# Rotary-angle work moved between two projection passes, and the query rotation moved behind the key/value projection, in a two-block transformer kernel

## What was changed

The loads of positions, frequencies and the causal mask are issued at the step "angles" instead of a step of their own at the head; "angles" stands behind part 0's normalisation instead of behind its second tile, on all engines. VectorE waits for the finished sines at the end of "angles" instead of at the rotation of the key part. The first pair's weights are loaded ahead of the two gains. In each pair the query rotation and the copy of the rotated key part come after the eight key/value pieces, in a piece of their own, instead of ahead of them.

```diff
-def sp_positions(K):
+def sp_angles(K):
     io, S = K.io, K.S
     K.sp.q.dma_start(K.causal[:, :], ...)
     K.sp.q.dma_start(K.pos[:, :], ...)
     K.sp.q.dma_start(K.freq[:, :], ...)
...
@@ dve_angles
         v.q.tensor_scalar(r, r, -3.1415925, None, ALU.max).then_inc(*S.dve_op.up(("angle", i)))
+    v.wait_ge(S.act_op, ("cs", 1))
...
 def dve_kpe_rope(K):
-    K.v.wait_ge(K.S.act_op, ("cs", 1))
     K.v.wait_ge(K.S.act_op, ("kpe", NT - 1))
     dve_rope(K, K.kpe[:, :, :].unsqueeze(2), 1, "kpe")
...
 def order_compressed(o):
-    o.do("positions")
+    o.do("pair_load", 0)
     o.do("gqkv")
-    o.do("pair_load", 0)
     w_in = o.io["w_in"][0]
     for part, tiles in ((0, 4), (1, 3)):
...
             o.do("compressed", part, t)
-            if (part, t) == (0, 1):
-                o.do("angles")
         o.do("cnorm", part)
+        if part == 0:
+            o.do("angles")
...
@@ order_pair
     for t in range(NT):
         o.do("q", pair, t, ring)
         yield
-    o.do("pair_rope", pair)
     for t in range(NT):
         o.do("kv", pair, t, ring)
         yield
+    o.do("pair_rope", pair)
+    yield
     for name in ("q", "k"):
         for h in range(2):
             for t1 in range(0, NT, 4):
                 o.do("head_turn", pair, name, h, t1, ring)
                 yield
```

More of the change, by code:

```diff
@@ L3276, in sync_program @@
             "handover": sp_handover, "gates_close": sp_gates_close, "rwkv_consts": sp_rwkv_consts,
-            "finish_0": sp_finish_0, "finish_4": sp_finish_4, "gqkv": sp_gqkv, "positions": sp_positions,
+            "finish_0": sp_finish_0, "finish_4": sp_finish_4, "gqkv": sp_gqkv, "angles": sp_angles,
             "pair_load": sp_pair_load, "gate_load": sp_gate_load, "branch_load": sp_branch_load,
```

## What the kernel has to compute

```python
def rope_tables(positions):
    half = QK_ROPE_DIM // 2
    inv_freq = ROPE_THETA ** (-jnp.arange(half, dtype=jnp.float32) / half)
    ang = positions.astype(jnp.float32)[..., None] * inv_freq
    return jnp.cos(ang), jnp.sin(ang)

def mla_branch(z, cos, sin, g_q_a, w_uq, g_kv_a, w_ukv, w_o_mla):
    B, S, _ = z.shape
    c_q, c_kv, k_pe = jnp.split(z, [Q_LORA_RANK, Q_LORA_RANK + KV_LORA_RANK], axis=-1)   # 384, 256, 32
    q = (rmsnorm(c_q, g_q_a) @ w_uq).reshape(B, S, MLA_HEADS, QK_HEAD_DIM)               # 8 heads of 64+32
    q_nope, q_pe = jnp.split(q, [QK_NOPE_DIM], axis=-1)
    q_pe = apply_rope(q_pe, cos[:, :, None, :], sin[:, :, None, :])
    kv = (rmsnorm(c_kv, g_kv_a) @ w_ukv).reshape(B, S, MLA_HEADS, QK_NOPE_DIM + V_HEAD_DIM)
    k_nope, v = jnp.split(kv, [QK_NOPE_DIM], axis=-1)
    k_pe = apply_rope(k_pe, cos, sin)
    qh = jnp.concatenate([q_nope, q_pe], axis=-1)
    kh = jnp.concatenate([k_nope, jnp.broadcast_to(k_pe[:, :, None, :], (B, S, MLA_HEADS, QK_ROPE_DIM))], axis=-1)
    o = causal_block_attention(qh, kh, v, QK_HEAD_DIM ** -0.5)
    return o.reshape(B, S, MLA_HEADS * V_HEAD_DIM) @ w_o_mla
```

## Where the time went without the edit

| | |
|---|---|
| median of 3 runs | 3759.97 us (3757.82 to 3760.97) |
| profiled execution, its own time | 3757.82 us, span 3756.5 us |
| busy over the span: PE, DVE, ACT, POOL | 94%, 47%, 35%, 28% |
| PE busy, 820 to 837 us (part 0) | 17.00 of 17.00 us |
| PE busy, 837 to 860 us (part 1) | 23.00 of 23.00 us |
| PE busy, 885 to 945 us (pair 0 of attention) | 53.67 of 60.00 us |
| DVE busy, 885 to 945 us | 42.53 of 60.00 us |

### Its profile

How to read it: one execution, slowest core, us unless ns; L and a number is a source line. 1 busy time by engine, 2 the same in 40 slices (tenths; PEclk the granted TensorE clock), 3 DMA queues, 4 the chain that set the end, 5 groups by cost and what they waited for, 6 DMA issues and landing times.

```text
span 3756.5 us, 48568 instructions
## 1 busy us (share of the span) xinstructions
PE 3528.6 (94%) x20382; PEld 2866.4 (76%) x20382; DVE 1776.0 (47%) x2375; ACT 1304.1 (35%) x2197; POOL 1051.0 (28%) x592
## 2 busy tenths in 40 slices
PE   6999989898989999999998989999797999999998
PEld 5777777797757778888886667777585878888886
DVE  4553647235664533233324538884433453434435
ACT  4332333334443322222123447771222332323233
POOL 3212111210003333333331126762233322322321
PEclk9899999899999999999999999999898999999999
DMA  4102010010015511111112232223444411111111
GB/s 143 40 9 63 18 42 24 29 47 27 1 37 169 159 45 45 51 46 51 51 45 72 85 101 76 85 76 95 153 149 134 145 48 45 51 46 51 45 51 51
DMA packets 282233, 253.66 MB, mean 68 GB/s; under 512 B 11477, under 2 KB 221841, under 8 KB 282016
## 3 DMA queue, kind: packets, MB, share of 16 engines
q1 hardware_dynamic: 267408, 216.29, 18.9%
q10 hardware_dynamic: 11520, 25.17, 1.7%
q0 software_dynamic: 3088, 9.10, 0.6%
HBM read 213.81 MB, written 36.70 MB: 67 GB/s over the span
## 4 chain that ended last, share of the span: by engine, by line


## 5 line engine op out<-in xcount | busy, mean ns | idle before, releaser
L404 POOL TENSOR_TENSOR weight_lo<-stage,weight_hi 128x1024 fp32r<-128x1024 f32 (+4 forms) x265 | 626.1, 2367 | 1475.1 <-ACT weight_hi L396 1446.3
L367 PE MATMUL psum<-hT_hi,weight_hi 128*128 128x512 f32 x2240 | 889.4, 397 | 9.9 <-DVE hT_lo L553 7.2
L368 PE MATMUL psum<-hT_lo,weight_hi 128*128 128x512 f32 x2240 | 878.5, 392 | 0.0
L369 PE MATMUL psum<-hT_hi,weight_lo 128*128 128x512 f32 x2240 | 878.0, 392 | 0.0
L367 PEld LDWEIGHTS psum<-hT_hi,weight_hi 128*128 128x128 f32 x2240 | 425.1, 190 | 107.2 <-issue 12.4
L368 PEld LDWEIGHTS psum<-hT_lo,weight_hi 128*128 128x128 f32 x2240 | 425.6, 190 | 91.7 <-issue 4.3
L369 PEld LDWEIGHTS psum<-hT_hi,weight_lo 128*128 128x128 f32 x2240 | 424.5, 190 | 89.3
L396 ACT ACTIVATE weight_hi<-stage 128x1024 fp32r<-128x1024 f32 (+4 forms) x329 | 315.7, 975 | 457.7 <-PE psum L369 406.8
L2009 DVE TENSOR_TENSOR x<-x,psum 128x512 f32<-128x512 f32 x432 | 289.6, 685 | 215.6 <-PE psum L369 214.9
L367 PE MATMUL psum<-weight_hi,act_hi 128*128 128x512 f32 x864 | 339.0, 392 | 0.0
L369 PE MATMUL psum<-weight_hi,act_lo 128*128 128x512 f32 x864 | 338.7, 392 | 0.0
(11 more groups left out here) (375 smaller groups left out, 5355.7 us busy)
## 6 DMA issues: line engine op xcount, KB each, us to landing
stage<-in_w_in SPq DMA_DIRECT2D x64, 512.0 KB, 4.0
stage<-in_w_up SPq DMA_DIRECT2D x44, 512.0 KB, 3.9
scratch_gates<-gate ACTq DMA_DIRECT2D x64, 256.0 KB, 2.0
gs<-scratch_gates SPq DMA_DIRECT2D x64, 256.0 KB, 2.7
stage<-in_w_out SPq DMA_DIRECT2D x32, 512.0 KB, 4.5
stage<-in_w_ffn_up SPq DMA_DIRECT2D x32, 512.0 KB, 4.2
stage<-in_w_ffn_down SPq DMA_DIRECT2D x32, 512.0 KB, 3.7
stage<-in_w_down SPq DMA_DIRECT2D x22, 512.0 KB, 3.5
```

The lines of the kernel that those rows point to most:

```text
L367: q.matmul(out, stat[0], mov[0], start=first, stop=False)
L368: q.matmul(out, stat[0], mov[1], start=False, stop=False)
L369: return q.matmul(out, stat[1], mov[0], start=False, stop=final)
L404: g.q.tensor_tensor(lo, K.staged(w), hi.bitcast(F32), ALU.subtract).then_inc(*S.w_lo_pool.up(w))
```

## Measured

Run time went up by 0.73%.

The changed kernel takes 3788.14 us (median of 6 runs, 3782.67 to 3794.95) against 3760.32 us (6 runs, 3757.82 to 3768.84) for the kernel before: ratio 1.0073, 95% interval 1.0056 to 1.0090, so 27 us slower (21 to 34). The way was foretold, the size was not: 3778 us with a range up to 3785.

What follows compares the result with a forecast made beforehand. The prediction took TensorE as the limit, busy without a gap in the projection and 94% busy. It summed 12 us of gap, 1.5 of clock and 4.5 of rotation to 18 us, so 3778 us, range 3770 to 3785.

Steps and rivals of the forecast that it cites:

- The step on the angles: Boundary of projection parts 0 and 1: TensorE idles 12 us for the cast of the positions, plus 1.5 us of lower clock.
- nothing else in the angles step costs: Projection: moved loads and waits cost nothing else; position loads go later but should land before 843.8 us.
- the first pair is untouched: First pair: nothing changes, as VectorE has no work of its own between the query and key/value pieces.
- the term for the rotation: Three other pairs: cover before the first head transpose falls from eight pieces to one; TensorE loses 1.5 us each, 4.5 in all.
- The counter-case: Attention units: later rotation frees VectorE for scores, downstream waits absorb the 12 us gap; about 3763 us, within 0.2% given 0.04.

## Afterwards

### Why the prediction was right in its way and wrong in its size

**The main cause.** The change put two short pieces of VectorE work directly ahead of TensorE instructions that need them, with no TensorE work in between. TensorE, the busy engine, then waits once 11.62 us for the cast of the positions (VectorE first normalises the eight tiles of query columns, part 0 of the projection) and three times 3.09 us for the rotation of the queries; the clock is low behind some of these gaps. With the moved angles step alone the kernel took 3774.03 us and with the moved rotation alone 3775.39 us, against 3760.79 us before: 13.2 and 14.6 us, and the sum of them is the 27.8 us by which the changed kernel is slower (3788.14 against 3760.32 us).

**The step on the angles was right.** It said 12 us of TensorE idle, since the cast would come behind a multiply that ended at 843.8 us, and 1.5 us of clock. The trace has 11.62 us of wait. The last matmul of part 0 started 0.6 us later than in the kernel before and the first of part 1 (the key/value columns) 12.6 us later, so 12.0 us were lost between them. Behind the gap the stretch 845 to 850 us ran at a granted clock of 0.65, and by the end of part 1 the delay was 14.3 us, 1.7 us more. That is 13.7 us, and the kernel with this half alone measured 13.2.

**That nothing else in the angles step costs was right.** With only the loads, the cast and the transpose put back early, and the arithmetic, the table load and the sines left late, TensorE was busy for all of 820 to 860 us, and the kernel took 3777.73 us, 2.3 us over the moved rotation alone. The loads did not cause the gap either: in the changed kernel VectorE had no idle time between its last multiply and the cast. That late loads may matter is suggested by the kernel with the early cast: its loads were issued behind larger ones, and TensorE waited 3.00 us for the cast.

**That the first pair is untouched was right.** No head transpose of pair 0 waited for the rotation in any run; the waits are three, for the three fed pairs.

**The step that failed is the term for the rotation.** The forecast gave the rotation one piece of cover ahead of the first head transpose and put the loss at 1.5 us of its 2.2 us a pair, 4.5 us in all. The trace of the changed kernel shows no cover at all, as the piece that holds the rotation has no TensorE work: TensorE's last transposes end at 940.12 us, VectorE first copies their result, begins the rotation at 940.85, ends it at 943.07, and the head transpose starts at 943.21. The wait is the whole rotation plus the time by which VectorE trails TensorE, 3.09 us, twice the forecast, and 9.3 us over the three pairs. With the rest that a pair lost, the three cost 3.4, 3.4 and 5.1 us, 11.9 us in all, in the changed kernel's trace, and 4.7, 3.4 and 5.1 us, 13.2 us in all, in that of the moved rotation alone, whose runs put the term at 14 us (10 to 18) instead of 4.5.

What the term lacks by that kernel's median is 10.1 us (14.6 less 4.5), and the time was missed by as much (3788.14 less 3778). That the two agree so closely is partly luck, as the interval is 8 us wide. Of the 10.1 us the longer waits are 4.8 (9.3 less 4.5). Another 2.6 to 3.9 us are what the pairs lost beyond their waits. The forecast had no term for the clock in the pairs, and this was right where the changed kernel only took over a low stretch that the kernel before had too (mean clock 0.97 in both, 3.4 us lost), but not in the last fed pair (1.00 before, 0.98 after, 5.1 us lost). The remaining 1.4 to 2.7 us were not taken apart. The kernel with the rotation alone was already 1.5 us behind ahead of its first rotation, after a slow stretch in the first pair's query projection, and part of the rest may be that.

**The counter-case was wrong.** It held that a later rotation might free VectorE for scores and that waits downstream would absorb the gap. The waits of the transposes of probabilities for VectorE did not shrink: 12 waits of 13.5 us in all after, 12 of 13.1 us before, and 9.3 us of new waits beside them. The attention stage absorbed nothing, as the delay was 28.3 us at the last score. Behind it the traces differ: the changed kernel ended its span 31.4 us behind, while the one with the rotation alone was 14.7 us behind at the last score and 11.4 us at the end (3767.9 against 3756.5 us).

**Cover, not place, decides.** With the rotation behind five of the eight key/value pieces instead of behind all eight, the kernel took 3762.09 us (ratio 1.0000, 0.9990 to 1.0011) and no head transpose waited for it. That kernel also kept the rotation inside a key/value piece instead of in a piece of its own. The two were not parted by a run, but a pair with the extra piece and an unchanged clock lost 3.4 us, of which the wait is 3.1.

**What stays open.** The profiled execution of the changed kernel is 31.4 us longer in span, 3 us more than it had lost at the last score. That part lies in stages that the change does not touch, and the six runs spread over 12 us by themselves; it was not taken apart. Of the 28.3 us at the last score, 1.7 us came in the first pair's query projection, which other kernels lost without the first gap. Each trace is a single execution, so it shows the causes better than their sizes. Why the attention gaps were followed by a low clock in two pairs and not in the third was not tried.

### What to carry to other kernels

When a step that several engines share is moved, look, on each engine apart, at what now stands directly ahead of its part: the question is not whether the busy engine needs the result, but whether a single instruction of that engine does, since everything behind it waits too. A short producer on a second engine is free only while the busy engine has independent work behind the point where the producer starts; here three small pieces, with the scores and transposes between them, were enough to hide 2.2 us, and none meant the whole 2.2 us plus the distance by which the producer trails. So price such a wait from the moment when the busy engine runs out of other work to the moment when the producer ends, and not by the producer's length alone.

### What the runs showed of the hardware

A gap of 11.62 us was followed by about 1.7 us lost at the lower clock. A much shorter one can cost about as much: the stretch 864 to 868 us of the kernel before ran at 0.61, (1 - 0.61) x 4 = 1.6 us lost, behind a wait of 3.12 us. Such a fall is not certain either. Three kernels have the same three gaps of 3.09 or 3.10 us ahead of the head transposes, and the 5 us behind them ran at 0.66, 0.66 and 1.00 in the changed kernel, at 0.50, 1.00 and 1.00 with the rotation alone, and at 1.00, 1.00 and 0.50 with the cast put back early. And the kernel before ran at 0.66 over 949 to 954 us with no wait of TensorE longer than 1.7 us since 920 us.

A fall also comes and goes between kernels in a place where their work is the same. From the first query projection of pair 0 to its first key/value projection the kernel before took 7.9 us, the changed one 9.6, and the line of the query projection shows the slow matmuls (minimum, median and maximum in ns: the longest took 657 instead of 401); before, then after:

```profile
L1502 PE MATMUL psum<-wqkv,cT x192: 323/326/401, 868.1 to 1024.1; 128*128 128x192 f32 x192
```

```profile
L1502 PE MATMUL psum<-wqkv,cT x192: 323/326/657, 882.5 to 1047.3; 128*128 128x192 f32 x192
```

It would be easy to charge these 1.7 us to the change. But the kernel with the rotation alone, which has no gap of 11.62 us, took 9.6 us there too, and so did the one with the rotation three pieces earlier, while the one with the cast put back early took 7.9. TensorE's waits for the normalised tiles just ahead of it differ little, 3.1 and 3.2 us in all in the two kernels with 7.9 us, 3.6 to 3.8 us in those with 9.6 us; what tips it was not tried.
